# A decoder layer rebuilt: softmax by query rows, DMA transposes, gates in two passes

### What is the reference?

```python
def _sink_attend(q, k, v, dist, valid, sinks):
    s = jnp.einsum('...qhgd,...khd->...hgqk', q, k).astype(jnp.float32) * (HEAD_DIM ** -0.5)
    s = s - _alibi_slopes()[:, :, None, None] * dist[..., None, None, :, :]
    s = jnp.where(valid[..., None, None, :, :], s, NEG_INF)
    sink = sinks.astype(jnp.float32)[:, :, None, None]
    m = jnp.maximum(jnp.max(s, axis=-1, keepdims=True), sink)
    p = jnp.exp(s - m)
    p = p / (jnp.sum(p, axis=-1, keepdims=True) + jnp.exp(sink - m))
    return jnp.einsum('...hgqk,...khd->...qhgd', p.astype(v.dtype), v)
...
    h = _rmsnorm(x, norm1_g) * (1.0 + sc1) + sh1
    proj = h @ w_in
    cuts = np.cumsum([D_CONV, D_CONV, D_CONV, Q_WIDTH, KV_WIDTH, KV_WIDTH, D_MODEL]).tolist()
    b_gate, c_gate, xa, q, k, v, ga, gb = jnp.split(proj, cuts, axis=-1)
    u = c_gate * xa
    uc, new_conv = _causal_conv(u, conv_buf, conv_w)
    ya = (b_gate * uc) @ w_conv_out
...
    yb = o @ w_attn_out
    mixed = jax.nn.sigmoid(ga) * ya + jax.nn.sigmoid(gb) * yb
    x = x + g1 * (mixed @ w_mix_out)

    h2 = _rmsnorm(x, norm2_g) * (1.0 + sc2) + sh2
    a, val = jnp.split(h2 @ w_up, 2, axis=-1)
    ac, new_ffn = _causal_conv(a, ffn_buf, ffn_conv_w)
    x = x + g2 * ((jax.nn.gelu(ac, approximate=False) * val) @ w_down)
```

### What does the change do?

Scores are computed with queries on partitions, four heads of one tile of queries to a unit. VectorE adds the position term and takes the row maximum, ScalarE takes the exponential with the row sum, VectorE divides, and a DMA transposes the weights so that TensorE can multiply them with the values. The normalised activations are transposed by DMA as well and modulated in place. Units are laid at equal distances of work among the convolution and the gate of the convolution branch; the gate of the attention branch is a second pass. The sample tokens are four more units of the last chunk. The sigmoid is computed from a tanh, the keys are no longer projected twice, and one of the feed-forward convolution's three taps moves from VectorE to ScalarE. The down projection takes its weights in three pieces instead of four.

```diff
 
     units = []
-    for block in ([("q", j) for j in range(4)], [("q", j) for j in range(4, 8)], [("k", h) for h in range(4)]):
...
+def order_mid(ci):
+
+    steps = [(j, gi) for j in range(8) for gi in range(2)]
+    sizes = [g[1] for g in CHUNKS[ci]["groups"]]
...
+    for s, (j, gi) in enumerate(steps):
+        n = sizes[gi]
+        base.append((("cx", j, gi), 16 * n))
+        base.append((("cb", j, gi), 8 * n))
+        if s > 0:
+            base.append((("cu",) + steps[s - 1], 3 * sizes[steps[s - 1][1]]))
+        if ci == 0 and gi == 1 and j < 4:
+            base.append((("adaT", 4 + j), 0))
...
+    total = sum(w for b, w in base)
+    units = [UNIT_BASE[ci] + i for i in range(len(units_of(ci)))]
+    span = MID_SHARE * total / (len(units) + 3)
+    out, pend, done, nxt = [], [], 0.0, 0
+    extras = []
+    slot = 0
+    for b, w in base:
+        while slot < len(units) + 3 and done >= slot * span:
+            out += [p[1] for p in pend]
+            pend = []
+            if slot >= 3 and UNITS[units[slot - 3]][0] == "p":
+                out.append(("PV", units[slot - 3]))
+            if 1 <= slot <= len(units):
+                g = units[slot - 1]
+                out.append(("N", g))
+            if slot >= 2 and slot - 2 < len(units) and UNITS[units[slot - 2]] == ("s", 3):
+                out.append(("BD", 0))
+            if slot >= 3 and UNITS[units[slot - 3]] == ("s", 3):
+                out.append(("sPV", 0))
+                pend.append([2, ("sPV", 1)])
+            if slot < len(units):
+                g = units[slot]
+                out.append(("S", g))
+                pend += [[1, ("R", g)], [2, ("E", g)], [3, ("F", g)]]
+            slot += 1
+        out.append(b)
+        done += w
+        for p in pend:
+            p[0] -= 1
+        out += [p[1] for p in pend if p[0] <= 0]
+        pend = [p for p in pend if p[0] > 0]
+    assert slot == len(units) + 3 and not pend
     return out
 
 
+MID_SHARE = 0.9
+
...
 def order_tail(ci):
-
     n = ntiles(ci)
...
-        out += [("T", 3), ("up", 0, 0), ("T", 4), ("up", 1, 0), ("up", 0, 1), ("up", 1, 1)]
+    out = [("mix", tt) for tt in range(n)]
+    out += [("up", 0, 0), ("up", 1, 0), ("M", 2), ("up", 0, 1), ("up", 1, 1)]
...
-            def norm_T(which, ci, tt):
-                b = norm_bank(which, ci, tt)
-                e.wait_ge(S["act_xn"], at("act_xn", which, ci, tt))
-                if which == 1 and ci == 0 and tt == 0:
-                    e.wait_ge(S["d_id"], 16)
-                take(b, b + 1)
-                for kc in range(8):
-                    ins = e.transpose(ps_bf[:, b + kc // 4, (kc % 4) * 128:(kc % 4 + 1) * 128], xn[tt % 2][:, kc * 128:(kc + 1) * 128], ident_b[:])
-                ins.then_inc(S["pe_T"], tick("pe_T", which, ci, tt))
-                held[b + 1] = [("dve_hT", (which, ci, tt))]
-                held[b] = held[b + 1] if is_sample(ci, tt) else [("act_hT", (which, ci, tt))]
...
+            def scores(ci, g):
...
+                    for m2 in range(2):
+                        for half in range(2):
+                            ins = e.matmul(ps[:, half, m2 * 256 + lo:m2 * 256 + 256],
+                                           lhsT=AR[half * 64:(half + 1) * 64, 4 * c + 2 * u + m2, qs:qs + 128],
+                                           rhs=kT[half * 64:(half + 1) * 64, c, qs + lo:qs + 256], start=True, stop=True)
+                    ins.then_inc(S["pe_S"], tick("pe_S", g))
...
+            def weighted(ci, g):
...
+                e.wait_ge(S[name], at(name, *key))
+                lone = first_key(ci, qb) > 0
...
+                    hk = 2 * c + half
+                    for kb in ([1] if lone else [0, 1]):
+                        rhs = PT[PROMPT_NO[g] % 3][:, 2 * half:2 * half + 2, :] if lone else (
+                            PT[PROMPT_NO[g] % 3][:, :, :].rearrange("p (e b) q -> p e b q", b=2)[:, 2 * half:2 * half + 2, kb, :])
+                        ins = e.matmul(ps[half * 64:(half + 1) * 64, 4, u * 256:(u + 1) * 256].rearrange("p (m q) -> p m q", m=2),
+                                       lhsT=vsb[:, qb + kb, hk * 64:(hk + 1) * 64], rhs=rhs, start=(lone or kb == 0), stop=(kb == 1))
+                ins.then_inc(S["pe_PV"], tick("pe_PV", g))
+                held[4] = [("act_o", (ci, qb, c))]
+
...
+            def sample_weighted(ci, c):
...
+                    e.matmul(ps[half * 64:(half + 1) * 64, 4, 0:512], lhsT=vsb[:, vt, hk * 64:(hk + 1) * 64], rhs=bd[hk],
+                             start=True, stop=False)
+                for s in range(16):
+                    for half in range(2):
+                        hk = 2 * c + half
+                        out = ps[half * 64:(half + 1) * 64, 4, :].rearrange("p (m q) -> p m q", m=4)[:, :, s * 8:s * 8 + 8]
+                        ins = e.matmul(out, lhsT=vc[s // 8][:, s % 8, hk * 64:(hk + 1) * 64],
+                                       rhs=PTs[:, s, hk * 32:(hk + 1) * 32].rearrange("p (m q) -> p m q", m=4), start=False, stop=(s == 15))
+                ins.then_inc(S["pe_sPV"], tick("pe_sPV", c))
+                held[4] = [("act_o", ("s", c))]
+
...
+            def exps(ci, g, part):
...
+                for i in (2 * part, 2 * part + 1):
+                    if unit[0] == "p":
+                        lo, hi = first_key(ci, unit[1]), 257
+                    else:
+                        lo, hi = 0, 137
+                    ins = e.activation(out=ex[slot][:, i, lo:hi], in_=sn[slot][:, i, lo:hi], func=AF.Exp,
+                                       scale=slope_of(head_of(unit[2], unit[3], i)) if unit[0] == "p" else slope_rows,
+                                       bias=smx[:, slot, 3, i:i + 1], accum_out=smx[:, slot, 1, i:i + 1])
+                ins.then_inc(S["act_P"], tick("act_P", g, "ab"[part]))
+
...
+                e.activation(out=C_sb[gi][:, 0:n], in_=ps[:, b, 0:n], func=AF.Identity, scale=w2).then_inc(
+                    S["act_fa"], tick("act_fa", ci, jf, gi))
+                if ci == LAST:
...
+            def biased(ci, g):
...
+                e.wait_ge(S["pe_S"], at("pe_S", g))
+                for part in range(2):
+                    in0 = ps[:, part, 0:2 * width].rearrange("p (m k) -> p m k", m=2)[:, :, lo:hi]
+                    ins = e.tensor_tensor(out=sn[slot][:, 2 * part:2 * part + 2, lo:hi], in0=in0,
+                                          in1=bias[:, lo:hi].unsqueeze(1).to_broadcast([128, 2, hi - lo]), op=ALU.add)
+                ins.then_inc(S["dve_M"], tick("dve_M", g))
+
...
+            def maxima(ci, g):
...
+                e.tensor_reduce(out=smx[:, slot, 0, :], in_=sn[slot][:, :, lo:hi], axis=AX.X, op=ALU.max, negate=True).then_inc(
+                    S["dve_nm"], tick("dve_nm", g, 0))
+                e.wait_ge(S["dve_nm"], at("dve_nm", g, 0))
+                e.tensor_tensor(out=smx[:, slot, 3, :], in0=smx[:, slot, 0, :], in1=slopes, op=ALU.mult).then_inc(
+                    S["dve_nm"], tick("dve_nm", g, 1))
+
...
+            def normalise(ci, g):
...
+                e.reciprocal(out=smx[:, slot, 2, :], in_=smx[:, slot, 1, :]).then_inc(S["dve_rc"], tick("dve_rc", g))
+                e.wait_ge(S["dve_rc"], at("dve_rc", g))
...
+                for i in range(4):
+                    if unit[0] == "p":
+                        lo = first_key(ci, unit[1])
+                        n = 256 - lo
+                        ins = e.tensor_scalar(out=P[slot][:, i * n:(i + 1) * n], in0=ex[slot][:, i, lo:256], scalar1=smx[:, slot, 2, i:i + 1],
+                                              scalar2=None, op0=ALU.mult)
...
+                e.wait_ge(S["act_fa"], at("act_fa", ci, jf, gi))
                 if gi == 0 and (ci > 0 or jf < 2):
                     e.wait_ge(S["dve_fh"], at("dve_fh", ci, jf))
-                if ci == 0 and jf == 0 and gi == 0:
-                    e.wait_ge(S["d_vecB"], 16)
-                if jf > 0:
-                    e.wait_ge(S["dve_fc3"], at("dve_fc3", ci, jf - 1, gi))
-                e.tensor_scalar(out=accv, in0=taps[0], scalar1=wcol[0], scalar2=None, op0=ALU.mult).then_inc(
-                    S["dve_fc1"], tick("dve_fc1", ci, jf, gi))
-                e.wait_ge(S["dve_fc1"], at("dve_fc1", ci, jf, gi))
                 e.scalar_tensor_tensor(out=accv, in0=taps[1], scalar=wcol[1], in1=accv, op0=ALU.mult, op1=ALU.add).then_inc(
                     S["dve_fc2"], tick("dve_fc2", ci, jf, gi))
...
+            def turn(which, ci, tt):
+
+                name = "d_t%d" % (tt % 2)
+                e.wait_ge(S["act_xn"], at("act_xn", which, ci, tt))
+                e.dma_start_transpose(out=hT[:, :, tt * 128:(tt + 1) * 128], in_=xn[tt % 2][:, 0:D]).then_inc(
+                    S[name], tick(name, which, ci, tt, by=16))
+
+            def turn_weights(g):
+                unit = UNITS[g]
+                name, key = moved_sem(g)
+                e.wait_ge(S["dve_ps"], at("dve_ps", g))
+                if unit[0] == "s":
```

(169 more changed lines are left out.)

1109 lines of the change are left out of this document (524 added, 585 removed).

### Where does the old version spend its time?

The page is one execution under the profiler, slowest core; times in us unless marked ns, Lnnn a source line. Parts: engine busy times, 40 slices in busy tenths (PEclk is TensorE's granted clock), DMA queues, the critical chain, the costliest instruction groups (busy, mean ns, idle before and its releaser), DMA issues.

```text
span 1499.2 us, 27935 instructions; the slowest of 8 cores (1480.0 to 1499.2 us)
## 1 busy us (share of the span) xinstructions
PE 1269.7 (85%) x9508; PEld 719.1 (48%) x9508; DVE 698.0 (47%) x1539; ACT 508.7 (34%) x1025; POOL 93.5 (6%) x179
## 2 busy tenths in 40 slices
PE   1596889997999999889997899799499999687777
PEld 0353545553555455555563555346465555243333
DVE  0233443235788444444235687335134424466625
ACT  3423333116333543454116333333124413422202
POOL 0000000000010000000000000001000000000000
PEclk9799999998999999999998999899579999899989
DMA  9946653863687769422754552659914376445173
GB/s 187 149 98 120 113 103 84 135 117 71 111 143 123 157 105 237 108 45 54 140 90 81 83 94 51 126 99 168 220 23 85 61 141 113 84 79 89 32 128 107
DMA packets 36216, 163.26 MB, mean 109 GB/s; under 512 B 4656, under 2 KB 7600, under 8 KB 29232
## 3 DMA queue, kind: packets, MB, share of 16 engines
q0 software_dynamic: 27120, 130.62, 51.0%
q1 hardware_dynamic: 8960, 30.85, 6.3%
HBM read 282.11 MB, written 13.89 MB: 197 GB/s over the span
## 4 chain that ended last, share of the span: by engine, by line
PE 52%; DVE 16%; DMA 10%; issue 10%; ACT 9%; DVEq 1%; ACTq 0%; SPq 0%; POOL 0%; POOLq 0%
PE ps L364 34%; PE ps L701 10%; DVE C_sb L1246 5%; DVE C_sb L1243 3%; DMA arena<-cv 3%; DVE B_sb L1251 3%; DMA ring<-wmg_t 2%; PE ps L570 2%; ACT pT L841 2%; DMA x<-xin 2%; ACT uext L892 2%; DMA ring<-wdn_t 2%; PE ps L518 2%; ACT hT L778 1%; DVE pT L1111 1%
## 5 line engine op out<-in xcount | busy, mean ns | idle before, releaser
L364 PE MATMUL ps<-hT,ring 128*128 128x512 bf16 (+2 forms) x4608 | 764.9, 322 | 76.6 <-DVE arena L1258 33.1
L364 PEld LDWEIGHTS ps<-hT,ring 128*128 128x128 bf16 x4608 | 412.1, 99 | 394.8 <-issue 125.6
L701 PE MATMUL ps<-ring,arena 128*128 128x512 bf16 x748 | 168.8, 386 | 20.3 <-DMA ring<-wdn_t 20.0
L903 ACT ACTIVATE ge<-B_sb 128x512 bf16<-128x512 bf16 (+2 forms) x132 | 66.7, 505 | 254.1 <-DVE B_sb L1251 235.3
L701 PEld LDWEIGHTS ps<-ring,arena 128*128 128x128 bf16 x748 | 73.4, 99 | 110.0 <-issue 28.4
L364 PE MATMUL ps<-arena,ring 128*128 128x512 bf16 (+2 forms) x768 | 125.8, 317 | 0.0
L364 PEld LDWEIGHTS ps<-arena,ring 128*128 128x128 bf16 x768 | 70.1, 98 | 48.2
L1193 DVE TENSOR_TENSOR C_sb<-ps,sga 128x512 bf16<-128x512 f32 (+2 forms) x48 | 25.7, 536 | 133.9 <-PE ps L364 133.1
L841 ACT ACTIVATE pT<-ps 128x1024 bf16<-128x1024 f32 (+1 forms) x68 | 63.7, 943 | 55.1 <-PE ps L549 55.1
L1251 DVE SCALAR_TENSOR_TENSOR B_sb<-uext,vecB_sb,C_sb 128x512 bf16<-128x512 bf16 (+1 forms) x110 | 71.0, 645 | 19.8 <-DVE C_sb L1246 19.2
L988 DVE TENSOR_SCALAR hT<-ps,modT 128x128 bf16<-128x128 bf16 x128 | 34.8, 336 | 97.3 <-PE ps L374 97.1
(11 more groups left out here) (128 smaller groups left out, 1072.9 us busy)
## 6 DMA issues: line engine op xcount, KB each, us to landing
ring<-wup_t POOLq DMA_DIRECT2D x66, 512.0 KB, 6.3
ring<-wmg_t POOLq DMA_DIRECT2D x24, 1024.0 KB, 9.4
ring<-wcv_t POOLq DMA_DIRECT2D x24, 768.0 KB, 9.9
ring<-wdn_t POOLq DMA_DIRECT2D x12, 768.0 KB, 8.1
x<-xin SPq DMA_DIRECT2D x17, 512.0 KB, 13.6
y<-x SPq DMA_DIRECT2D x17, 512.0 KB, 8.1
ring<-wadaT_t POOLq DMA_DIRECT2D x8, 1024.0 KB, 13.4
ring<-wdn_t POOLq DMA_DIRECT2D x12, 640.0 KB, 8.5
```

The costliest lines, as they stand in the source:

```text
L364: ins = e.matmul(ps[:, b, 0:n], lhsT=lhs(kc), rhs=rhs(kc), start=(kc == 0), stop=(kc == 7))
L701: ins = e.matmul(ps[:, tt, 0:512], lhsT=AR[:, jf, tt * 128:(tt + 1) * 128], rhs=wv[:, jf - a, :], start=(jf == 0), stop=(jf == NJF - 1))
L903: e.activation(out=ge[gi][:, 0:n], in_=B_sb[gi][:, 0:n], func=AF.Gelu).then_inc(S["act_ge"], tick("act_ge", ci, jf, gi))
```

### What were the times without the change?

| | before |
|---|---|
| median of 3 runs | 1501.65 us |
| lowest to highest | 1497.64 to 1583.18 us |
| span of the profiled execution, slowest core | 1499.2 us |
| spans of the 8 cores | 1480.0 to 1499.2 us |
| TensorE busy with matmuls | 1269.7 us (85%) |
| VectorE busy | 698.0 us (47%) |
| ScalarE busy | 508.7 us (34%) |
| GpSimd busy | 93.5 us (6%) |
| DMA traffic of the queues | 163.26 MB, mean 109 GB/s |

### What happened to the run time?

The edit cost 5.3% of the run time.

The changed kernel took 1578.31 us (median of 4 runs, 1574.59 to 1583.9) beside 1501.76 us for the kernel before on the same chip. The ratio is 1.053, 95% interval [1.049, 1.056]: it is slower by 5.3%.

A forecast was written before the change was run, and what follows sets the result against it. TensorE set the pace before; afterwards VectorE and TensorE would have about equal work in the attention pass. 1501.65 - 20 (attention and gates) - 50 (sample attention) - 35 (transposes) gave about 1395 us, range 1320 to 1490 us.

The forecast's parts named there:

- TensorE sets the pace before, and gets less to do: Second chunk before: TensorE busy 118.7 of 133 us in convolution and attention; half the value-side matmuls and normalisation transposes leave it.
- VectorE has 143 us of work in the first pass, TensorE about as much, so the pass takes 160 us: Convolution, attention and first gate: 24 units at some 4.5 us, 107 us, less 33 us dropped elsewhere; 160 us expected.
- The second gate takes 34 us: Separate pass for the attention branch's gate: 34 us; with the 160 us pass, against 201 us before, 7 us less per chunk.
- The sample attention saves 50 us: Last chunk: sample attention, most of an 85 us stretch, is shared in among the convolution, 50 us less.
- Taking the transposes off TensorE gives 35 us back in mix and down projection: Mix stretches and down projections: without 272 transposes, 23 us busy and 55 us of waits before them, about 35 us back.
- The strongest way to the other side: Attention: DMA transposes of about 10 us queue on SyncE, 240 us per chunk, kernel some 1580 us; slower by over 2%: 0.19.
- the halved key projection: Key projection, no longer done twice: its saving was counted as nothing beside the risks.

### Why was the prediction wrong?

I predicted 1395 us, 1320 to 1490 us; measured were 1578 us. A unit is the attention of four heads for one tile of queries, and ratios are to the kernel before. **The main cause is the pass in which units of attention are laid among the convolution and the first gate. With the second gate it takes 268, 243 and 196 us in the three chunks instead of 239, 201 and 161 us. It is held by two chains that hide each other: a round of 6.77 us for each unit, in which VectorE waits for the exponentials before it touches the next unit, and DMA transposes that take 2.4 to 25.7 us to land because weight loads are in flight beside them. With VectorE adding and taking the maximum of the next unit before it divides, the kernel got 1.3% faster; with an eighth of the weight columns loaded in these passes, 2.8%; with both 6.6% (99 us): 1482 us, ratio 0.987 [0.983, 0.991]. That last kernel leaves out seven eighths of those weights, so it shows the cause and is no time to be had.**

- *TensorE sets the pace before, and gets less to do.* Its busy time did fall over the whole span, from 1269.7 to 1224.8 us. In the second chunk, from the convolution to the last gate, it did not: 186.1 us before and 188.8 us after, with fewer matmuls (1113 for 1544) at a lower granted clock, 0.86 for 0.99 up to the last unit of attention.
- *VectorE has 143 us of work in the first pass, TensorE about as much, so the pass takes 160 us.* This step failed: in the second chunk it took 206 us, with VectorE busy for 119 us and TensorE for 152 us. What was missing is the order, and any term for the transposes. In program order a division waits for the exponentials of its own unit, and the next unit's addition stands behind it; 27 slots of 6.7 us (24 units and 3 to finish the last) are 181 us of the 193 us up to the last unit, before any wait for a transpose. With both chains loosened the pass took 161 us, so the sum of the work would have been right for a kernel whose order and loads allow it.
- *The second gate takes 34 us, half of the 68 us that both gates took.* It took 41 us, with TensorE busy all the time. The 68 us were not the whole of the gates: before, one of the eight column blocks of both gates took 10.4 us, which is 83 us for eight and 42 us for half of that (an estimate from the trace), and two of the eight had run by the time the 68 us began. So even with both chains loosened this chunk took 161 and 42 us, no less than the 201 us of the kernel before.
- *The sample attention saves 50 us.* As a stretch of its own it did go: 85 us with the projections became 43 us. But its four units joined the slow round, and the last chunk's convolution, attention and gates took 196 us in place of 161 us. The two together saved 7 us.
- *Taking the transposes off TensorE gives 35 us back in mix and down projection.* The sign was wrong. The start took 20 us more, the mix 14 us more in the first two chunks and 7 us less in the third, the down projections 28 and 19 us more and then 11 us less. The larger part is an order again: in the down projection VectorE modulated the next chunk's tiles, for which it waited, ahead of the evictions for which TensorE waited. With that moved behind alone the kernel took 2.7% less, 40 us. At the start the first transposed tile landed 37.8 us after its issue, at 64.2 us; the input loads issued before it in the same queue had landed only by 59.7 us, and weight loads of up to 1 MB were in flight beside it.
- *The strongest way to the other side: transposes of 10 us each, one after another, 1580 us.* That the time came out so is luck; the mechanism was right only in part. Their median was 4.7 us, not 10 us; a few of 15 to 26 us did the harm. With the weight loads made light the longest took 7.7 us, and even so the kernel stayed at ratio 1.024, since VectorE's round held it.
- *Counted as nothing or not at all: the halved key projection and the feed-forward's tap on ScalarE.* The first two chunks' projections took 7 and 6 us less, and the last chunk's up projection 26 us less (115 to 89 us), where TensorE had been busy for only 88 us and had waited 26.2 us for VectorE. No run put either back, so that these two did it is read from the stretches and not shown.

What stays open: how much of the loss at the start and in the mix stretches another order of loads and transposes would give back was not tried with whole transposes. And no kernel with all its weights was run in which both chains are loosened.

### What carries over to other kernels?

Where an engine's program alternates between a step that waits for a neighbour and one that feeds it, add up the round in program order before the busy times; put the next unit's feeding steps ahead of this unit's waiting step. A DMA on the dependence path is priced by what else is in flight at that moment, not by its median. Making it smaller helps only in part: with VectorE's order already changed, transposes of an eighth of the size gave 41 us, and light weight loads with whole transposes 82 us. When removing either of two suspects brings little, remove both before calling either innocent: here 1.3% and 2.8% alone were 6.6% together. And give a stretch of a trace its true ends before a sum is built on half of it.

### What did the runs show of the hardware?

- A DMA transpose of 256 KB (128 x 1024 bf16) landed 3.1 us after its issue in the median with light weight loads beside it (2.4 to 7.7 us), and 4.7 us with full ones (2.4 to 25.7 us). The Trainium skill, "Advanced Engine Details and Errata", section "X-Bar Transpose (TRN2)", says that transposing DMAs are as fast as ordinary ones; with light loads that agrees roughly with the trace, where an ordinary load of 512 KB of gate weights took 5.6 us in the same run.
- A transpose of 32 KB beside full weight loads took 2.7 us in the median and up to 15.6 us; with VectorE's order changed as well it took up to 22.2 us. So a small transpose can be as late as a large one, though on the whole it landed sooner. The Trainium skill, "DMA: Bandwidth & Descriptors", section "Rules for kernel authors", says that DMAs issued from different engines run on the same 16 DMA engines and interleave; the trace agrees, the transposes being issued from SyncE and the loads from GpSimd, with a DMA share of 1.21 in the 26 us of the slowest transpose.
- Issuing a transpose normally held SyncE's queue for 1.2 to 1.3 us, but up to 29.0 us at the start, where the DMA share was 1.04, and the input loads behind it in the same queue waited too: in the first down projection one issue took 13.17 us, and the input tile behind it landed after another 10.33 us.
- The maximum over 4 x 257 elements took VectorE 1.2 us and the four divisions together 0.87 us; an exponential of 257 columns with its sum took ScalarE 0.49 us from start to start.
